# Loading two memory token chunks and the first weight unit in halves, each half with its own semaphore

## The edit

The first three big transfers, chunk 0, chunk 1 and weight unit 0, are each cut in two by contraction tile: tiles 0 to 3 and tiles 4 to 7. SyncE issues the three first halves, then the three second halves. The first halves add to three new semaphores, the second halves to the ones that the whole transfers had. VectorE and ScalarE wait for the first half of their chunk before tile 0 and for the second before tile 4. TensorE waits for the first half of unit 0 before k = 0 and for the second before k = 4. ScalarE also waits for the first half of chunk 0 before it squares the chunk, beside the wait for the second half inside `squares`.

```diff
+        first_half = [sem(n) for n in ("x0_half", "x1_half", "w0_half")]
...
             sp.dma_start(cols[:], a["vectors"]).then_inc(vec_loaded, 16)
-            load_x(0)
-            load_x(1)
-            load_w(0)
+            halves = (slice(0, KT // 2), slice(KT // 2, KT))
+            for b, ks in enumerate(halves):
+                for j in range(2):
+                    sp.dma_start(x_in[:, j, ks, 0:P], a["x_chunks"][j][:, ks]).then_inc(x_loaded[j] if b else first_half[j], 16)
+                sp.dma_start(raw(0)[:, ks], a["weights"][0].rearrange("p (k c) -> p k c", k=KT)[:, ks]).then_inc(w_loaded[0] if b else first_half[2], 16)
             load_w(1)
...
             def mem_keys(u):
-                wait_loaded(pe, u)
+                if u:
+                    wait_loaded(pe, u)
+                else:
+                    pe.wait_ge(first_half[2], 16)
                 out_free(u)
                 for k in range(KT):
                     if u == 0:
+                        if k == KT // 2:
+                            wait_loaded(pe, u)
                         pe.wait_ge(mem_scl[0], k + 1)
                         pe.wait_ge(mem_scl[1], k + 1)
...
-            act.wait_ge(x_loaded[1], 16)
+            act.wait_ge(first_half[1], 16)
             for k in range(KT):
+                if k == KT // 2:
+                    act.wait_ge(x_loaded[1], 16)
                 nc.scalar.activation(A_mem[:, k, P:2 * P], x_in[:, 1, k], ACT.Copy, scale=cols[:, V_MEM, k:k + 1]).then_inc(mem_scl[1], 1)
+            act.wait_ge(first_half[0], 16)
             squares(0)
...
-            dve.wait_ge(x_loaded[0], 16)
+            dve.wait_ge(first_half[0], 16)
             for k in range(KT):
+                if k == KT // 2:
+                    dve.wait_ge(x_loaded[0], 16)
                 nc.vector.tensor_scalar(A_mem[:, k, 0:P], x_in[:, 0, k], cols[:, V_MEM, k:k + 1], None, ALU.mult).then_inc(mem_scl[0], 1)
```

## The computation

```python
def rms_norm(x, g):
    y = x * lax.rsqrt(jnp.mean(x * x, axis=-1, keepdims=True) + RMS_EPS)
    return y * g

def mem_kv(mem, g, w):                 # mem (1, 256, 1024), w (1024, 2048)
    kv = rms_norm(mem, g) @ w
    mk, mv = jnp.split(kv, 2, axis=-1)
```

## Where the time went without the edit

| What | Value |
|---|---|
| median of 3 runs | 626.23 us |
| time of the profiled execution | 625.73 us |
| span of its slowest core (core 3) | 623.9 us |
| TensorE busy | 603.5 us, 97% of the span |
| VectorE busy | 266.3 us, 43% |
| ScalarE busy | 127.8 us, 20% |
| data read from memory by one core | 121.21 MB |
| mean rate of the transfers | 199 GB/s |

### One profiled run, no edit

The page is one execution under the profiler, slowest core; times in us unless marked ns, Lnnn a source line. Parts: engine busy times, 40 slices in busy tenths (PEclk is TensorE's granted clock), DMA queues, the critical chain, the costliest instruction groups (busy, mean ns, idle before and its releaser), DMA issues.

```text
span 623.9 us, 10601 instructions; the slowest of 8 cores (621.4 to 623.9 us)
## 1 busy us (share of the span) xinstructions
PE 603.5 (97%) x4392; PEld 569.6 (91%) x4392; DVE 266.3 (43%) x733; ACT 127.8 (20%) x296; POOL 18.7 (3%) x44
## 2 busy tenths in 40 slices
PE   3999999999989999999999999999999999999995
PEld 2889999999978887899987889999999999999995
DVE  3242221759848889825564321111113722222003
ACT  4103311231423331110247320000012200001000
POOL 3000000000000000000000000000001000000000
PEclk9999999999999999999999999999999999999998
DMA  8996787347376000064694466688988778878821
GB/s 237 307 312 195 264 246 215 98 143 266 135 145 175 2 0 1 1 239 152 199 343 148 130 209 206 214 267 271 304 265 276 238 264 279 273 269 268 269 101 38
DMA packets 39184, 124.19 MB, mean 199 GB/s; under 512 B 9272, under 2 KB 9912, under 8 KB 38624
## 3 DMA queue, kind: packets, MB, share of 16 engines
q1 hardware_dynamic: 39136, 123.51, 62.8%
HBM read 121.21 MB, written 2.28 MB: 198 GB/s over the span
## 4 chain that ended last, share of the span: by engine, by line
PE 94%; DVE 3%; DMA 1%; ACT 1%; issue 1%; SPq 0%; DVEq 0%
PE PS L508 47%; PE PS L913 7%; PE PS L635 6%; PE PS L649 6%; PE PS L522 5%; PE PS L531 5%; PE PS L683 3%; PE PS L587 2%; PE PS L618 2%; PE PS L695 2%; PE PS L666 2%; DMA w_raw<-in_weights 1%; PE PS L820 1%; PE PS L844 1%; PE PS L808 1%
## 5 line engine op out<-in xcount | busy, mean ns | idle before, releaser
L508 PE MATMUL PS<-A_own,w_raw 128*128 128x144 f32 (+1 forms) x1152 | 155.6, 293 | 0.0
L508 PEld LDWEIGHTS PS<-A_own,w_raw 128*128 128x128 f32 x1152 | 150.4, 190 | 1.6 <-issue 1.5
L508 PE MATMUL PS<-f_op,w_raw 128*128 128x144 f32 x704 | 87.0, 286 | 0.0
L508 PEld LDWEIGHTS PS<-f_op,w_raw 128*128 128x128 f32 x704 | 86.5, 190 | 0.4 <-issue 0.2
L1477 DVE SCALAR_TENSOR_TENSOR c_out<-ext,taps,c_out 128x174 f32<-128x174 f32 x240 | 76.7, 393 | 0.0
L913 PE MATMUL PS<-G_op,w_raw 128*128 128x144 f32 x352 | 43.3, 286 | 0.0
L913 PEld LDWEIGHTS PS<-G_op,w_raw 128*128 128x128 f32 x352 | 43.2, 190 | 0.0
L1676 DVE SCALAR_TENSOR_TENSOR ga<-g_th,PS 128x144 f32<-128x144 f32 x24 | 7.3, 304 | 81.1 <-PE PS L508 81.1
L522 PE MATMUL PS<-A_mem,w_raw 128*128 128x256 f32 x128 | 31.5, 406 | 10.5 <-DMA w_raw<-in_weights 10.5
L522 PEld LDWEIGHTS PS<-A_mem,w_raw 128*128 128x128 f32 x128 | 25.7, 205 | 14.3 <-issue 10.5
L531 PE MATMUL PS<-w_raw,A_mem 128*128 128x128 f32 x256 | 29.7, 277 | 0.0
(11 more groups left out here) (265 smaller groups left out, 764.2 us busy)
## 6 DMA issues: line engine op xcount, KB each, us to landing
w_raw<-in_weights SPq DMA_DIRECT2D x202, 512.0 KB, 4.7
w_raw<-in_x_rows SPq DMA_DIRECT2D x8, 512.0 KB, 7.9
A_hist<-in_x_chunks SPq DMA_DIRECT2D x7, 512.0 KB, 5.3
x_in<-in_x_chunks SPq DMA_DIRECT2D x3, 512.0 KB, 6.8
C_S<-in_state_c SPq DMA_DIRECT2D x1, 1028.0 KB, 9.5
out_state_s<-C_S SPq DMA_DIRECT2D x1, 1028.0 KB, 7.0
cache_kT<-in_cache_k SPq DMA_DIRECT2D x1, 1024.0 KB, 12.7
cache_v<-in_cache_v SPq DMA_DIRECT2D x1, 1024.0 KB, 11.9
```

The costliest lines, as they stand in the source:

```text
L508: last = nc.tensor.matmul(out_tile(out_no(u), width), raw(u)[:, k], moving(k), start=k == 0, stop=k == KT - 1)
```

## Measured

Run time stayed within half a per cent, down by 0.2%.

The changed kernel's median is 625.45 us over 22 runs (before 626.01 us in the same comparison). The ratio of the two is 0.998, with a 95% interval of 0.9973 to 0.9987. Runs in which a die was disturbed by a lower clock are left out of every ratio here; the medians still hold them. 0.998 x 626.01 is 624.8 us: a gain of about 1.25 us (0.8 to 1.7), inside the range that was given and about half of the 2.6 us forecast.

A forecast was written before the change was run, and what follows sets the result against it. The prediction took TensorE's 10.5 us wait for weight unit 0 at the start as the bound. Starting 2.8 us earlier, less 0.2 us for completions and waits, gained 2.6 us: 626.23 - 2.6 = 623.6 us, range 622.7 to 625.1 us.

The forecast's parts named there:

- What bounds the kernel: TensorE's 10.5 us wait before its first matmul; time won before unit 2 is kept, with 603.6 to 604.2 us following unit 1.
- The first halves: Opening loads: 768 KiB landed at 7.70 us, TensorE starting at about 7.75 instead of 10.55 us, 2.8 us earlier.
- midpoint rule: Opening loads: 768 KiB land midway between chunk 0 (6.91 us) and chunk 1 (8.50 us), at 7.70 us.
- The copies' cover: ScalarE's copies of tiles 0 to 3, 0.3 us each, stay ahead of TensorE's 0.88 us per k and cost nothing.
- SyncE: Three more issues of about 0.45 us each at the start, hidden behind the queue: cost 0.
- The second half's wait: TensorE at k = 4: reached at 11.0 to 11.3 us, unit 0's last half in at 10.45 us, cover 0.5 to 0.8 us.
- A: Rival: the moment TensorE's speed rises at the start stays fixed; gain 1.3 us, 624.9 us; chance 0.14.
- A's sign: The excess of TensorE's first 32 instructions over 7.07 us growing to 4 us would show that A holds.
- Unit 1: TensorE's wait for weight unit 1 after unit 0: up to 0.6 us lost again on some cores, 2.4 us kept.
- B: Rival: the opening halves land nearly together, start after 10.2 us, gain 0.3 us or less, 626.0 us; chance 0.10.
- C: Rival: opening transfers cost by packets, not bytes; last half at 15.8 us, TensorE stalls 1.7 us, 627.9 us; chance 0.06.

The follow-up runs named there:

- e1: Changed kernel with the six halves issued in the order of the kernel before, every engine waiting for both halves; ratio 1.001, mean span +0.85 us.
- e10: e7 with every engine waiting for both halves before it starts; ratio 1.0009, mean span +0.62 us.
- e12: e7 with its 2 KiB rows at a pitch of 4 KiB (2 KiB of padding), in memory of its own; ratio 0.998, mean span -1.14 us.
- e11: e7 with its 2 KiB rows at a pitch of 3 KiB (1 KiB of padding); ratio 0.9959, mean span -2.26 us.
- e7: Changed kernel with each half packed in memory of its own, rows right behind each other; ratio 0.9957, mean span -2.34 us.
- e3: Kernel before with 24 added constant matmuls on TensorE ahead of its first operands; 625.36 us in the one run that counts, before 626.7 us.
- e2: Kernel before with the three transfers cut by partition (0 to 63, 64 to 127), every engine waiting for both halves; ratio 1.0025, mean span +1.75 us.
- e8: Kernel before with only weight unit 0 cut in two halves, chunks 0 and 1 whole; ratio 0.9991, mean span -0.58 us.
- e9: e7 with 19 added constant matmuls on TensorE ahead of the first operands; ratio 0.996, mean span -3.11 us.

## Looking back

### Why the prediction was right and where it was wrong

**What bounds the kernel: right.** The start was the place, and what is won there is kept. Core 2's span less the end of its unit 1 is 623.2 - 19.44 = 603.8 us in the changed kernel, core 7's 621.0 - 17.16 = 603.8 us, and all eight cores lie within the 603.6 to 604.2 that were named.

**The first halves: the step that failed, in its size.** The midpoint rule on each core gives a mean start of 7.25 us, a gain of 2.6 us; measured are 8.57 us and 1.29 us. The first two halves kept to it: chunk 1's half was in at 6.45 us on the mean where chunk 0 had been in at 6.32 us. The third did not: it landed at 8.5 us, 2.0 us behind the second, where 0.9 us was forecast. Two things were priced too low. Cutting a 512 KiB transfer in two costs: 0.6 to 0.85 us of span for the three (e1, e10), where 0.2 us was taken off. And halves of rows at a pitch of 4 KiB are slow, 1.1 us (e12 against e11), which was priced at nothing. With the 2.96 us that early use is worth (e10 against e7) that makes 2.96 - 0.62 - 1.1 = 1.24 us. These are differences between the same few runs, so the sum only says again that e12, which has every part of the change, gains 1.14 us of span; the test is that e12's ratio is the changed kernel's, 0.998. The row that was taken as nearest, a store at 338 GB/s in packets under 2 KB, says something of packet size in a store and nothing of a load or of a pitch.

**The copies' cover and SyncE: right.** The copies stayed ahead on the cores shown, and the later issues cost nothing that can be seen.

**The second half's wait: wrong in its cover.** It was to have 0.5 to 0.8 us of cover with unit 0's last half at 10.45 us on core 3. On the mean it landed at 11.3 us, 1.5 us later than the whole had, so the cover was gone. The three cores that started earliest waited for it: core 7 for 1.03 us, more than the 0.3 us allowed, and cores 3 and 5 by their weight loads for 0.66 and 0.37 us. The others were hidden by their late start. That is part of why 1.29 us at the first matmul are 0.79 us at the means; the rest, longer half speed on some cores, is within what the cores scatter by. The excess over 7.07 us was 2.1 to 3.0 us, far from the 4 us that A's sign asked for.

**Unit 1: small, on one core.** Up to 0.6 us were computed for starts near 6.6 us. Only core 7 started near that, at 6.92 us, and its weight loads waited 0.41 us for unit 1.

**The rivals.** A was wrong in kind (e3), though its 624.9 us is close to the 624.8 us measured: the right number for a wrong reason. Over the 80 cores of the ten profiles without added matmuls the length from the first matmul to the means hardly depends on the start (it changes by -0.05 us per us of start, correlation -0.14), where A wants -0.5. B said that the halves land together, and on core 2 the third half did land just before the fourth (10.2 and 10.89 us), but not on core 7. C named the right danger, transfers that cost more than their bytes, with far too high a price: the last half landed at 11.3 us on the mean, not at 15.8. That the packet is the unit of the price is not borne out by e2.

### What to carry to other kernels

Cut a transfer only where the early use is worth more than the cut: here three cuts of 512 KiB cost 0.6 to 0.85 us, and the use brought 3 us. Lay the parts out in memory as they are read: half rows at a pitch of 4 KiB, their other halves read only later, ran at 191 GB/s from 5 to 7 us, and packing the halves, or changing their pitch to 3 KiB, brought 259 and 265 GB/s and gave back 1.1 us. When a wait ends with several semaphores, check the engine that the trace names against the landing of the data: in e8 and e9 it was the weights and not the copy. A rate for a new pattern of reads is not to be taken from another pattern with the same packet size; bound it, and let the bound move the forecast.

### What the runs showed of the hardware that was not expected

- Eight cores that read 2 KiB rows at a pitch of 4 KiB got 166 and 191 GB/s each from 5 to 7 us (changed kernel, e12), at a pitch of 3 KiB 265, packed 259, and 4 KiB rows packed 317 to 326. With both halves of each row in flight together (e1) the pitch of 4 KiB gave 246.
- Transfers over 64 partitions with 4 KiB rows (e2) ran at 246 GB/s, no faster than 128 partitions with 2 KiB rows (e1, 246), and delayed the first matmul by 2.1 us instead of 1.0.
- TensorE at full speed kept it over idle times of up to 1.73 us and had lost it after 2.15 and 2.17 us (e3). After that loss the granted clock's column reads 0.57 (11 to 13 us, core 2); at the first matmuls of the kernel before, which run at half speed too, it reads 1.00.
